# RWKV-7 branch of a decoder trunk: v centred over each head while it is turned, y squared and scaled from PSUM

**Trace summary.** One profiled execution on the slowest core, in us unless ns is written; L12 is line 12 of the kernel. 1 busy time (PEld: TensorE's weight loads), 2 busy tenths in 40 slices (PEclk: granted clock), 3 DMA queues, 4 the chain that ended last, 5 costly groups with the idle time before them and its releaser, 6 DMA issues.

```text
span 2719.5 us, 39968 instructions
## 1 busy us (share of the span) xinstructions
PE 2564.1 (94%) x15677; PEld 1715.6 (63%) x15677; DVE 1106.2 (41%) x1605; ACT 801.8 (29%) x986; POOL 103.9 (4%) x136
## 2 busy tenths in 40 slices
PE   7999999999999999999999999799988889888896
PEld 6888888887777777777788877343333333333342
DVE  5333333344556555556444322332323322333334
ACT  6333334433334443344222222111111111112112
POOL 0000000000000000000000000000000000000000
PEclk9999999999999999999999999799999999999998
DMA  5333333332322223223654532999999999999995
GB/s 167 103 98 108 108 105 95 101 101 73 96 69 64 79 79 89 59 80 86 217 152 142 176 109 110 387 421 421 422 422 422 422 421 422 422 421 422 422 421 214
DMA packets 312381, 594.38 MB, mean 219 GB/s; under 512 B 17098, under 2 KB 238918, under 8 KB 260550
## 3 DMA queue, kind: packets, MB, share of 16 engines
q1 hardware_dynamic: 303372, 559.71, 56.2%
q0 software_dynamic: 8912, 33.22, 3.2%
HBM read 578.02 MB, written 24.64 MB: 222 GB/s over the span
## 4 chain that ended last, share of the span: by engine, by line
PE 72%; DMA 18%; DVE 4%; issue 2%; ACT 2%; SPq 0%; DVEq 0%; ACTq 0%
PE in_z L160 34%; DMA ex_w_up<-in_expert_w_up_dram 17%; PE bank L2335 10%; PE bank L2362 4%; PE mg_z_rw L151 1%; PE mg_z_rw L150 1%; PE mg_z_rw L152 1%; PE in_z L151 1%; PE in_z L150 1%; PE in_z L152 1%; PE rw_b L1266 1%; PE rw_b L1257 1%; PE bank L2322 1%; DVE in_lo L192 1%; PE bank L2323 1%
## 5 line engine op out<-in xcount | busy, mean ns | idle before, releaser
L160 PE MATMUL in_z<-xn_hi,in_lo 128*128 128x512 f32 x1440 | 585.4, 407 | 0.0
L160 PE MATMUL in_z<-xn_hi,in_hi 128*128 128x512 f32 x1440 | 575.6, 400 | 5.9 <-DVE in_lo L192 4.4
L160 PE MATMUL in_z<-xn_lo,in_hi 128*128 128x512 f32 x1440 | 562.6, 391 | 0.0
L2335 PE MATMUL bank<-ex_w_gate,ex_xt_sb 128*64 128x512 f32 x768 | 356.6, 613 | 57.9 <-DMA ex_w_up<-in_expert_w_up_dram 57.9
L192 DVE TENSOR_TENSOR in_lo<-in_raw,in_hi 128x2048 fp32r<-128x2048 f32 x122 | 286.5, 2348 | 300.5 <-ACT in_hi L187 184.2
L2337 PE MATMUL bank<-ex_w_up,ex_xt_sb 128*64 128x512 f32 x768 | 357.5, 614 | 0.0
L160 PEld LDWEIGHTS in_z<-xn_hi,in_hi 128*128 128x128 f32 x1440 | 270.7, 188 | 70.1 <-issue 14.3
L160 PEld LDWEIGHTS in_z<-xn_hi,in_lo 128*128 128x128 f32 x1440 | 270.4, 188 | 62.5 <-issue 5.0
L160 PEld LDWEIGHTS in_z<-xn_lo,in_hi 128*128 128x128 f32 x1440 | 270.4, 188 | 61.4 <-issue 5.7
L2335 PEld LDWEIGHTS bank<-ex_w_gate,ex_xt_sb 128*64 128x64 f32 x768 | 104.1, 141 | 279.6 <-issue 279.6
L2362 PE MATMUL bank<-ex_w_down,const 128*64 128x512 f32 x512 | 228.8, 600 | 2.4 <-ACT const L2248 0.6
(11 more groups left out here) (487 smaller groups left out, 3417.6 us busy)
## 6 DMA issues: line engine op xcount, KB each, us to landing
ex_w_down<-in_expert_w_down_dram SPq DMA_DIRECT2D x128, 1024.0 KB, 21.2
ex_w_gate<-in_expert_w_gate_dram SPq DMA_DIRECT2D x96, 1024.0 KB, 21.4
ex_w_up<-in_expert_w_up_dram SPq DMA_DIRECT2D x96, 1024.0 KB, 25.5
in_raw<-in_w_in_dram SPq DMA_DIRECT2D x91, 1024.0 KB, 5.7
in_raw<-in_w_out_dram SPq DMA_DIRECT2D x32, 512.0 KB, 4.6
ex_w_gate0b<-in_expert_w_gate_dram SPq DMA_DIRECT2D x16, 1024.0 KB
ex_w_up0b<-in_expert_w_up_dram SPq DMA_DIRECT2D x16, 1024.0 KB
rt_then_ex_w<-in_expert_w_gate_dram SPq DMA_DIRECT2D x16, 1024.0 KB
```

The source lines that it names most:

```text
L160: return pe.matmul(out, w[:, k, :], x[:, k, :], start=(n == 0), stop=(n == PASSES * KT - 1), skip_group_check=True)
L2335: pe.matmul(gate_up[low, :], x_t[:, k, halves[u]], w_gate[n][u][:, j, :], start=start, stop=stop, skip_group_check=True)
```

**Starting point.**

| what | value |
|---|---|
| time, median of 3 (range) | 2718.67 us (2718.04 to 2720.47) |
| profiled execution: time, span | 2721.2 us, 2719.5 us |
| mean granted TensorE clock | 0.984 |
| TensorE matmuls busy | 2564.1 us (94%), 15677 instructions |
| VectorE busy | 1106.2 us (41%) |
| ScalarE busy | 801.8 us (29%) |
| chain that ended last | PE 72%, DMA 18%, DVE 4%, issue 2%, ACT 2% |

**Task.**

```python
def step(state, inp):
    rt, lwt, kt, vt, at, bt = inp
    sa = jnp.einsum('bhvk,bhk->bhv', state, at)
    state = (state * jnp.exp(lwt)[:, :, None, :] + sa[..., None] * bt[:, :, None, :]
             + vt[..., None] * kt[:, :, None, :])
    return state, jnp.einsum('bhvk,bhk->bhv', state, rt)
...
y = rwkv7_scan(r_h, heads(log_w), k_h, v_h, -kk, kk * a_h)
mean = jnp.mean(y, axis=-1, keepdims=True)
var = jnp.mean(jnp.square(y - mean), axis=-1, keepdims=True)
y = ((y - mean) * lax.rsqrt(var + RW_GN_EPS) * ln_w + ln_b)
y = y + jnp.sum(r_h * k_h * r_k, axis=-1, keepdims=True) * v_h
y = y.reshape(bsz, seqlen, RW_WIDTH) * g
```

**Change tried.** The turn of v to token rows is a product with `center` (the identity minus the mean over each head of 64) as moving operand in place of a transpose with the identity. The copy of y, the product for the mean and the subtraction are gone; ScalarE squares y straight from PSUM and VectorE scales it from there, each in two halves of 64 partitions. The variance product goes to twin[1]; one of the two `dense(12)` at the end of a pair is gone, two of its products go ahead of the turns (`dense(45)` becomes `dense(47)`), and the other ten are left to `dense(total)`. The PSUM tiles are allocated in the reverse order.

```diff
-        twin = [mem.psum(f"rw_b{b}", [P, 2, T]) for b in range(3)]
+        twin = [mem.psum(f"rw_b{b}", [P, 2, T]) for b in (2, 1, 0)][::-1]
+        center = mem.sb("rw_center", [P, P])
@@ ScalarE, end of a pair
                 act.wait_ge(y_done, p + 1)
                 for h, rows in enumerate(halves):
-                    act.activation(y_sb[rows, :], twin[2][rows, h, :], ACT.Copy).then_inc(y_copied, 1)
-                act.wait_ge(y_centered, p + 1)
-                act.activation(sq[:], y_mid[:], ACT.Square).then_inc(y_sq, 1)
+                    act.activation(sq[rows, :], twin[2][rows, h, :], ACT.Square).then_inc(y_sq, 1)
                 act.wait_ge(var_done, p + 1)
-                order.done(act.activation(g_rs[:], twin[0][:, 1, :], ACT.Ln, bias=eps[:], scale=1.0 / HALF))
+                order.done(act.activation(g_rs[:], twin[1][:, 1, :], ACT.Ln, bias=eps[:], scale=1.0 / HALF))
@@ VectorE, end of a pair
                 dve.wait_ge(bonus_sum, p + 1)
-                order.done(tt(bonus[:], twin[1][:, 0, :], v[:], ALU.mult))
-                dve.wait_ge(mean_done, p + 1)
-                dve.scalar_tensor_tensor(y_mid[:], twin[0][:, 0, :], -1.0 / HALF, y_sb[:], ALU.mult, ALU.add).then_inc(y_centered, 1)
+                tt(bonus[:], twin[1][:, 0, :], v[:], ALU.mult).then_inc(bonus_read, 1)
+                dve.wait_ge(bonus_read, p + 2)
                 dve.wait_ge(y_rs, p + 2)
-                order.done(tt(y_mid[:], y_mid[:], g_rs[:], ALU.mult))
+                for h, rows in enumerate(halves):
+                    order.done(tt(y_mid[rows, :], twin[2][rows, h, :], g_rs[rows, :], ALU.mult))
@@ VectorE, once
+            dve.scalar_tensor_tensor(center[:], keep["const"][:, CONST["block64"], :], -1.0 / HALF,
+                                     keep["const"][:, CONST["ident"], :], ALU.mult, ALU.add)
+            dve.sem_inc(bonus_read, 1)
@@ TensorE, start of a pair
+                pe.wait_ge(bonus_read, p + 1)
                 pe.wait_ge(y_rs, p + 1)
...
-                dense(45)
+                dense(47)
                 pe.wait_ge(operands_ready, 2 * p + 2)
                 pe.wait_ge(w_a_ready, 2 * p + 2)
                 for q4 in range(QUADS):
-                    mm = pe.transpose(twin[2][:, 0, P * q4:P * q4 + P], v[:, P * q4:P * q4 + P], ident)
+                    mm = pe.matmul(twin[2][:, 0, P * q4:P * q4 + P], v[:, P * q4:P * q4 + P], center[:], start=True, stop=True,
+                                   skip_group_check=True)
@@ TensorE, end of a pair
                 pe.matmul(twin[1][:, 0, :], block64, bonus[:], start=True, stop=True).then_inc(bonus_sum, 1)
                 dense(12)
-                pe.wait_ge(y_copied, 2 * p + 2)
-                pe.matmul(twin[0][:, 0, :], block64, y_sb[:], start=True, stop=True).then_inc(mean_done, 1)
-                dense(12)
-                pe.wait_ge(y_sq, p + 1)
-                pe.matmul(twin[0][:, 1, :], block64, sq[:], start=True, stop=True).then_inc(var_done, 1)
+                pe.wait_ge(y_sq, 2 * p + 2)
+                pe.matmul(twin[1][:, 1, :], block64, sq[:], start=True, stop=True).then_inc(var_done, 1)
                 dense(total)
```

More of the change, by code:

```diff
@@ L756, in phase_rwkv @@
         cols, one_ka, mus = mem.sb("rw_cols", [P, 7, 1]), mem.sb("rw_one_ka", [P, 1, 1]), mem.sb("rw_mus", [P, 3, 1])
-        y_sb, y_mid, at_turned = cum, lw, lw[:].rearrange("p (q i t) -> p q i t", i=2, t=RW_CHUNK)
+        mixed_z, y_mid, at_turned = cum, lw, lw[:].rearrange("p (q i t) -> p q i t", i=2, t=RW_CHUNK)
         halves = (slice(0, HALF), slice(HALF, P))
@@ L778, in phase_rwkv @@
         carry_zeroed = sems.sem("carry_zeroed")
-        y_done, y_copied, mean_done, y_centered, y_sq, var_done, y_rs, bonus_sum = sems.sem(
-            "rw_y_done", "y_copied", "rw_mean_done", "y_centered", "y_sq", "rw_var_done", "y_rs", "bonus_sum")
+        y_done, y_sq, var_done, y_rs, bonus_sum, bonus_read = sems.sem(
+            "rw_y_done", "y_sq", "rw_var_done", "y_rs", "bonus_sum", "bonus_read")
         y_ready, y_stored, y_free, y_split = sems.sem("rw_y_ready", "rw_y_stored", "rw_y_free", "rw_y_split")
@@ L998, in low_mix @@
                 dve.wait_ge(z_read[slot], count)
-                dve.tensor_tensor(y_sb[:], zc[u][:, 0:T], zc[u][:, 1:T + 1], ALU.subtract).then_inc(mixed, 1)
+                dve.tensor_tensor(mixed_z[:], zc[u][:, 0:T], zc[u][:, 1:T + 1], ALU.subtract).then_inc(mixed, 1)
                 dve.wait_ge(mixed, u + 1)
-                order0.done(dve.scalar_tensor_tensor(low[u][:], y_sb[:], mu[:, u:u + 1], zc[u][:, 1:T + 1], ALU.mult, ALU.add))
+                order0.done(dve.scalar_tensor_tensor(low[u][:], mixed_z[:], mu[:, u:u + 1], zc[u][:, 1:T + 1], ALU.mult, ALU.add))
                 order0.wait()
@@ L1172, in _ @@
             pe.wait_ge(keep["hg_y_ready"], HEADS)
+            pe.wait_ge(carry_zeroed, 1)
             def pair(p, q, half, last):
```

**Effect.** Change in run time: +1.3%.

| kernel | time, median | profiled span | granted clock | ratio to before, 95% interval |
|---|---|---|---|---|
| before | 2719.57 us (2718.04 to 2721.06) | 2719.5 us | 0.984 | |
| changed | 2755.14 us (2754.38 to 2758.88) | 2757.0 us | 0.975 | 1.0131 [1.0118, 1.0143] |

What follows compares the result with a forecast made beforehand. TensorE was taken to set the time in the eight RWKV pairs. The sum 6.8 - 3.2 + 2.0 + about 0.6 gave 6.2 us gained, so 2712.5 us, with 8 in 10 between 2709.0 and 2717.0.

Steps and rivals of the forecast that it cites:

- the gap ahead of the turns: Ahead of the turns of v, two moved dense products remove 0.25 us of TensorE time a pair, 2.0 us.
- nothing downstream to take it back: Behind the changed places in the pairs, nothing should take the gain back; no size was given.
- The removed product: In each pair, one float32 product for the mean goes, saving 0.85 us, 6.8 us over eight pairs.
- The float32 turns of v: Four turns of v take 0.85 us, not 0.49 us: 0.4 us more a pair, 3.2 us in all.
- the feared way: Turns of v: weight loads and matmuls not overlapping, 2.8 us more a pair, about 2732 us; chance of slower 0.04.
- The stall at the merge: In the last pair, earlier release of the merge's loads shortens its 2.6 us stall by about 1 us, 0.6 counted.

**Why the prediction was wrong.**

**The main cause.** Two dense products moved ahead of the turns of v pushed the first product of the third unit of weights in front of the masks' matmuls (those of kb with ar, whose results VectorE masks, L1235 before). TensorE then stood 3.6 to 3.7 us in each of the first seven pairs, and 5.0 us in the eighth, for a low part that ScalarE and VectorE begin to make only after the turns (30.5 us in all, 4.4 us before), and afterwards ran the masks' matmuls at a lower clock, in 3.2 to 3.7 us in place of 2.0 us. The kernel before with only this move took 2759.55 us, 37.5 us more than without it; the changed kernel with only this move taken back took 2720.21 us, 1.8 us under the kernel before beside it, a difference within the noise.

**The step that failed: the two moved products were counted as a gain of 2.0 us, the gap ahead of the turns, with nothing downstream to take it back.** The gap did close: the stage up to the turns grew by 0.20 us in the first pair with 0.46 us of work added, 0.26 us a pair as forecast. But the prediction looked only at the place to which the two products went, and not at what they push across a line behind it. The source had the numbers: 42 + 45 + 8 = 95 products ahead of the masks' matmuls, a unit of 48, and so 96 as the last that needs no new low part; by that count one could be moved, and two could not. With the same 47 ahead of the turns and one product taken from behind them, the long stall was gone and the kernel took 2719.03 us against 2722.05 us before. So it is neither the number of products ahead of the turns nor the new arithmetic, but which product stands first behind the eight.

**The 2.0 us were not to be had in these pairs even without the long stall.** In the first pair of each of the three kernels with the new turns, the product that needs the low part started 7.7 to 7.8 us after the turns began, however many products stood between, so work taken from behind the turns left a wait there. With 47 products ahead of the turns and 7 behind, the waits for low parts came to 9.6 us, against 4.3 us with 45 and 8, and the first seven pairs took 603.8 us against 603.5 us.

**How 30.5 us of waiting became more.** In the first pair the two stages behind the start of the turns, up to the masks' matmuls and from there to the levels, grew by 6.5 us together. About 0.4 us of that is the float32 product and 3.3 us the longer wait. The remaining 2.9 us or so are the same work at a lower clock: the masks' matmuls took 3.71 us in place of 1.98 us, the group behind them 1.06 us in place of 0.63 us, and the rest is in the dense products beside them. Over the first seven pairs the two stages grew by 41.1 us; reckoned in the same way, about 15 us of it is the lower clock, and the masks' matmuls alone make 11.0 us. The granted clock in the first pair was 1.00 up to the stall, 0.50 in the 5 us from 679 us and 1.00 again from 689 us. The Trainium skill, page "TensorE: Matmul & The Clock Gate", section "HAM oscillation — how this bites in real kernels", describes this for waits on a DMA: a TensorE that waits too long goes back to half its clock, and the next burst of work starts slow. The trace agrees, with a wait on another engine in place of a DMA. The prediction had no term for it, since it expected no stall.

**The removed product was sized about right.** One product for the mean was put at 0.85 us a pair. With the move taken back, the stage from the bonus product to the next pair fell from 12.62 us to 11.71 us in the first pair, 0.91 us.

**The float32 turns of v were sized about right, and the feared way did not come.** 0.4 us a pair was forecast, 3.2 us in all, with 0.85 us for the turns. In the changed kernel, where they follow a dense product without a wait, they took 0.88 us in the first pair against 0.49 us before. With this part alone in the kernel before they took 1.00 us, 0.5 us a pair more, and the kernel 3.4 us more. The 2732 us that would follow if weight loads and matmuls did not overlap were not seen. That was the only way named in which the kernel could end slower, beside a chance of 0.04; the way in which it did was not among those considered.

**The gain that was left, and where it went.** Removed and added work make 0.4 us a pair, and with the move taken back most pairs are 0.3 to 0.5 us shorter (85.88 us against 86.25 us in the first). But the third and the fifth pair start behind about 1.0 us each of TensorE idle time that no semaphore explains, at the two places where its loop over pairs goes back, and the seven distances sum to 603.5 us against 603.7 us. All three kernels with the new arithmetic as a whole have this idle time; the kernel before has none, nor has it with the move alone or the float32 turns alone. The Trainium skill, page "Runtime: NRT & Kernel Launch", section "Instruction fetch mechanics", says that a taken branch out of the instructions already at hand forces a fetch before execution goes on. That would fit these two places, but no run here tests it, and why the loop of the kernel before is spared stays open.

**The stall at the merge was read rightly in its direction.** It was expected to shrink by about 1 us, of which 0.6 us were counted. With 47 products ahead of the turns, the single stall of 2.6 us ahead of the merge's first products was 1.1 us in the changed kernel, 1.2 us in the kernel before with the move alone, and 2.5 us with the move taken back.

**What to carry to other kernels.**

When filler work is interleaved with a dependent chain, every filler product has a number, and some numbers have a condition of their own: a new buffer, a new unit of weights. Before moving n of them, count to the next such number at every later place of the schedule, and set it against when its producer can start. A gap closed ahead of that producer's trigger may only come back as a wait behind it. A stall can cost TensorE more than its length, because the work behind it may run at half the clock: here about 15 us on top of 23 us more of waiting, over the first seven pairs.

**What was not expected of the hardware.**

After a stall of 3.67 us the granted clock was 0.50 for the 5 us that followed, and 32 small matmuls took 3.71 us in place of 1.98 us, although TensorE had been busy without a gap in the 35 us before it. Shorter waits went either way. The first wait of the kernel with 47 products ahead of the turns and 7 behind, 1.07 us, left the clock at 1.00, but its eighth, 2.41 us, was followed by 5 us at a mean of 0.66:

```profile
1283.92:1288.92 5.00, 5.00 (x15) 3.95 (x16) 3.50 (x4) 0.00 (x0) 0.00 (x0) 0.66 0.83 242
```

In the kernel before, the eighth pair's wait of 1.78 us left the clock at 1.00, and the stall of 2.60 us ahead of the merge was followed by 0.66 as well.

A turn of a 128x128 float32 block as a transpose is one instruction, and four of them took 0.44 us where no wait stood ahead of them (the kernel before with the move alone) and 0.49 us behind a short one. As float32 products they are two instructions each, and the four took 0.88 us in the changed kernel, where no wait stood ahead of them, 0.22 us each. That is close to a quarter of the 0.85 us of a 512-column product. Behind a short wait of the weight loader, with the float32 turns alone in the kernel before, they took 1.00 us.
